# Spills of the first Fourier step: rows padded from 46 to 48, issued by ScalarE, modulation loads moved ahead

## The chip, the cores and the metric

One Trainium2 chip, 8 cores, one program on all of them and no traffic between them. The metric is the device time in microseconds (us) of the slowest core; lower is better. In the texts SP is SyncE, which here only issues DMAs, ACT is ScalarE, DVE is VectorE, PE is TensorE and POOL is GpSimd.

## The reference, cut to what matters

Two layers over 1024 latent tokens of width 1024 (16 rows of a grid 64 wide) and 256 context tokens. The even layer normalises the tokens, modulates them with `silu(c) @ ada_w`, and feeds an mLSTM branch and a 2-D Fourier mixer; the odd layer is a pooling mixer. The change touches only how the Fourier transform over time, and the loads around it, are done:

```python
mod_x = jax.nn.silu(c) @ ada_w[l] + ada_b[l]
shift_x, scale_x, gate_x = jnp.split(mod_x[:, None, :], 3, axis=-1)
hx = _rmsnorm(x, norm_g[l]) * (1 + scale_x) + shift_x
...
y = jnp.fft.fft2(ug, axes=(1, 3), norm='ortho').real
return jnp.einsum('btgc,gcd->btgd', y, fw.astype(f32)).reshape(B, T, D_B)
```

## The kernel before

Each core owns 8 of the 64 grid columns and works on a window of 23 columns (`WIN_W`), 8 to the left and 7 to the right of its own. It needs the Fourier transform over time only at the frequencies that belong to these columns. That transform is taken in two steps of 64 and 16 terms (`FA`, `FB`).

**First step, lines 853 to 855, called in TensorE's loop over `NCX + NCC` = 10 chunks.** A chunk of 128 tokens holds two residues `b2` of the time index modulo 16. For each of the 8 latent chunks:

- ScalarE takes the sums of squares of chunk i+2 (`squares`, lines 1299 and 1301), and the high part of chunk i (`x_high_of`, line 1308). The latter waits for the product i-2, since there are two buffers.
- VectorE scales chunk i+2 by its reciprocal root (`normalise`, lines 1683 and 1685).
- GpSimd takes the low part, the difference of chunk and high part (line 794; VectorE does it for chunk 0, line 1706).
- TensorE multiplies with the table `tab1` in three products per half of 512 columns, six matmuls in all, and then transposes the chunk in eight (line 917) for use later in `hx`. From chunk 4 on it also does one modulation block per chunk (`ada_block`, line 876): each block is one load of 128 rows of `ada_w` (512 KB). Four more blocks follow the loop.
- VectorE copies the product from PSUM into `st1[i % 3]` (`first_step`, line 1692). It has `DFT_M` = 92 partitions: 2 residues x 23 columns x real and imaginary part. From i = 3 on this waits for the spill of step i-3.
- ScalarE (even chunks) or VectorE (odd chunks) copies the transposed chunk into `hx` (lines 1317 and 1699).

PSUM has three places for these jobs, in the order product 0, transpose 0, product 1, and so on.

**The spills, `spill(i)`, line 600 and on, in SyncE's queue.** Step i goes to DRAM (`st1_scratch`) in two DMAs, one per residue, each of 46 partitions of 4096 bytes to 46 rows that lie 16 rows apart. SyncE waits for the copy of step i and issues both (line 605).

**SyncE's queue in this stretch** is written out by hand: the tokens with the tables between them, the two context chunks; then for each step its spill and behind it 0, 1, 1, 2, 2, 2, 2, 0 modulation loads (`load_ada`, line 597, into `NB_ADA` = 10 buffers); a wait for all spills (line 635); three reloads of spilled rows (`load_spilled`, line 615); the six modulation loads that are left, which wait for a buffer each; and the other reloads.

**Second step.** Six groups of four columns (`FG` = 6, the last with three): 128 or 96 spilled rows are reloaded into `v_raw` and split into a high part (ScalarE, line 1348) and a low part (VectorE for the first, line 1746, GpSimd for the others, line 802), and TensorE multiplies them with `tab2` in 24 matmuls. Ahead of it in ScalarE's order stand the rest of the copies into `hx` and the split of the modulation blocks 8 and 9 (line 1367); ahead of it in TensorE's order the last four of the first eight modulation blocks. What follows (projections, the mLSTM heads, the output products and the odd layer) is fed by weight tiles that SyncE loads as their places come free.

ScalarE issues DMAs already in later stages: four stores into `yb_scratch` (line 1436) and eight into `hw_scratch` (lines 1456 and 1458).

Of the kernel before, what the change touches and what calls it, by code (L numbers as in the profile page):

```python
# [36 lines left out]
WIN_W = OWN_W + max(WINDOWS) - 1  # L37
# [8 lines left out]
NCC, NCX = TC // P, T // P  # L46
ROWS_CH = P // GRID_W
DIAG = ROWS_CH * WIN_W
FB = 16
FA = T // FB  # L50
DFT_M = 2 * WIN_W * 2
C4 = 4
FG = -(-WIN_W // C4)

ADA_B, NORM_G, HEAD_G, C_VEC, CONV, G_BIAS, D_VAL = 0, 48, 64, 72, 88, 136, 137
NVEC = 139
# [104 lines left out]
def program(nc, vec_in, x_tok, ctx_tok, win_tok, ada_w, tiles, fourier_w, xw_in, scale_in, fg_in, ada_b1, tab_ident, tab1_in,  # L161
# [15 lines left out]
    with ExitStack() as stack:  # L177
        def sem(name):
            return stack.enter_context(nc.semaphore(name))
# [3 lines left out]
        def at(name, shape, dt, offset):  # L183
            return nc.alloc_sbuf_tensor_at(name, shape, dt, offset=offset)

        def size(shape):
            return -(-int(np.prod(shape[1:])) * 4 // 32) * 32
# [60 lines left out]
        x_raw = [r(f"x_raw{i}", [P, D]) for i in range(10)]  # L248
        tab1 = [r(f"tab1_{i}", [P, FB // 2, DFT_M], F32 if i == 0 else F32R) for i in range(3)]
        second = r.at  # L250
        x_hi, x_lo = [], []
        for i in range(2):
            x_hi.append(r(f"x_hi{i}", [P, D], F32R))
            x_lo.append(r(f"x_lo{i}", [P, D], F32R))
        st1 = [r(f"st1_{i}", [DFT_M, D]) for i in range(3)]
        hx = at("hx", [P, KB, TA], F32, HR + size([P, KB, TA]))
# [6 lines left out]
        NB_ADA = 10  # L263
# [129 lines left out]
        bank = [ps[i // 2][:, i % 2, :] for i in range(8)]  # L393
        st1_dram = nc.dram_tensor("st1_scratch", [FG * C4 * 2 * FB, D], F32)
        hw_dram = nc.dram_tensor("hw_scratch", [2, P, KB, NQ], F32)
# [8 lines left out]
        RT = Ring("start", sem, [p[:] for p in ps[0:3]], jobs_s)  # L404
# [103 lines left out]
        st1_spilled = [sem(f"st1_spilled{i}") for i in range(3)]  # L508
# [56 lines left out]
        def _(sp):  # L565
# [23 lines left out]
            def load_x(i):  # L589
                sp.dma_start(x_raw[i][:], x_tok[i] if i < NCX else ctx_tok[i - NCX]).then_inc(x_landed[i], 16)  # L590

            def load_ada(n):

                if n >= NB_ADA:
                    sp.wait_ge(ada_used, n - NB_ADA + 1)
                part, k = 1 - n // KB, n % KB
                sp.dma_start(ada_buf[n % NB_ADA][:], ada_w[0, k * P:(k + 1) * P, part * D:(part + 1) * D]  # L597
                             ).then_inc(ada_landed[n % NB_ADA], 16)

            def spill(i):  # L600

                RT.read(sp, ("dft", i))
                rows = st1_dram[:].rearrange("(q b) n -> b q n", b=FB)
                for b2 in range(2):
                    sp.dma_start(rows[2 * i + b2, 0:2 * WIN_W, :], st1[i % 3][b2 * 2 * WIN_W:(b2 + 1) * 2 * WIN_W, :]  # L605
                                 ).then_inc(st1_spilled[i % 3], 16)

            def load_spilled(at_g):
                if at_g == 3:
                    sp.wait_ge(v_low_first, 1)  # L610
# [13 lines left out]
            sp.dma_start(tab2[0][:], tab2_in).then_inc(c_tab2, 16)  # L624
            for i in range(NCX, NCH):
                load_x(i)
            more = 0
            for i, blocks in enumerate((0, 1, 1, 2, 2, 2, 2, 0)):

                spill(i)  # L630
                for n in range(blocks):
                    load_ada(more + n)
                more += blocks
            for i in range(3):
                sp.wait_ge(st1_spilled[i], 32 * len(range(i, NCX, 3)))
            for at_g in range(3):
# [1 line left out]
            for n in range(more, 2 * KB):  # L638
                load_ada(n)
            for at_g in range(3, FG):  # L640
                load_spilled(at_g)
# [76 lines left out]
            more = KB  # L718
# [131 lines left out]
        def _(pe):  # L850
# [48 lines left out]
            for i in range(NCX + NCC):  # L899
                if i < NCX:  # L900
# [7 lines left out]
                    for half in range(2):  # L908
                        c = slice(half * 512, half * 512 + 512)
                        ins = three(pair[0:DFT_M, half, :], tab1[1][:, i, :], tab1[2][:, i, :], x_hi[i % 2][:, c],  # L910
                                    x_lo[i % 2][:, c], True, True)
# [73 lines left out]
            for job in jobs_f:  # L985
# [11 lines left out]
                elif job[0] == "wu":  # L997
                    pe.wait_ge(xh_low, FG)
                    for ri in range(2):
# [283 lines left out]
        def _(act):  # L1283
# [26 lines left out]
            def turned(i):  # L1310

                pair = RT.wait(act, ("tr", i))
                src = pair.rearrange("p a (k t) -> p (a k) t", t=P)
                if i < NCX:
                    dst, src = X_OF(hx, i), src.rearrange("p k (b a) -> p k b a", b=2)
                    for b in range(2):
                        ins = act.activation(dst[:, :, b], src[:, :, b], ACT.Copy)
                else:
                    ins = act.activation(hx[:, :, (i - NCX) * P:(i - NCX + 1) * P], src, ACT.Copy)
                ins.then_inc(RT.out(("tr", i)), 1)  # L1320

            act.wait_ge(consts_set, 2)
            squares(0)
            act.wait_ge(c_tab1, 16)
# [3 lines left out]
            for i in range(NCX):  # L1328
                if i:
                    x_high_of(i)  # L1330
                if i >= 2 and i % 2 == 0:
                    turned(i - 2)
                squares(i + 2)
                if i == 2:
                    act.wait_ge(c_vec, 16)
                    act.activation(c_silu[:].rearrange("p s k -> p (s k)"), vec[:, C_VEC:C_VEC + 16], ACT.Silu
                                   ).then_inc(silu_c, 1)
            turned(NCX - 2)
            act.wait_ge(c_tab2, 16)
            act.activation(tab2[1][:], tab2[0][:], ACT.Copy).then_inc(tab_hi, 1)  # L1340
# [37 lines left out]
            act.activation(mod_row[0:2], flat(ps[3][0:2]), ACT.Copy).then_inc(row_read, 1)  # L1378
            for at_g in range(FG):
                if at_g == 1:  # L1380
                    xh_high_of(at_g)
                    ada_high_of(2 * KB - 1)
                if at_g + 2 < FG:
                    v_split(at_g + 2)
# [23 lines left out]
            for job in jobs_f:  # L1408
                if job[0] == "cf":
                    g = job[1]  # L1410
                    pair = RA.wait(act, job)
                    if g:
                        RA.wait(act, ("yb", g - 1))
                    act.wait_ge(xh_low, FG)
                    act.activation(cf_hi[:].rearrange("p i f d -> p i (f d)"), pair, ACT.Copy).then_inc(cf_high, 1)
# [44 lines left out]
            for h in range(HEADS):  # L1460
# [18 lines left out]
                for n in range(3):  # L1479
                    pair = RA.wait(act, ("v", h, n))  # L1480
                    a, b = V_FROM[n:n + 2]
# [94 lines left out]
            for h in range(HEADS):  # L1576
                for j in range(NCH):
                    n = h * NCH + j
# [45 lines left out]
            for step in LATE_STEPS:  # L1624
                n, g = step[0:2]
# [41 lines left out]
        def _(dve):  # L1667
# [19 lines left out]
            def first_step(i):  # L1687

                pair = RT.wait(dve, ("dft", i))
                if i >= 3:  # L1690
                    dve.wait_ge(st1_spilled[i % 3], 32 * (i // 3))
                dve.tensor_copy(st1[i % 3][:], flat(pair[0:DFT_M])).then_inc(RT.out(("dft", i)), 1)

# [593 lines left out]
def tables(core):  # L2287

    first = OWN_W * core - LEFT
    col = first + np.arange(WIN_W)  # L2290

    tab1 = np.zeros((2, FA, FB // 2, 2, WIN_W, 2))
    for i in range(FB // 2):
        for b2 in range(2):
            t = FB * np.arange(FA) + 2 * i + b2
            ang = 2 * np.pi * (np.outer(t, col) % T) / T
            tab1[b2, :, i, b2, :, 0] = np.cos(ang)
            tab1[b2, :, i, b2, :, 1] = -np.sin(ang)
    tab1 /= np.sqrt(T * DH)

    tab2 = np.zeros((C4, 2, FB, 2, GRID_H, C4))
    ang = 2 * np.pi * (np.outer(np.arange(FB), np.arange(GRID_H)) % FB) / FB
    for c in range(C4):
        tab2[c, 0, :, 0, :, c] = np.cos(ang)
        tab2[c, 1, :, 0, :, c] = np.sin(ang)
        tab2[c, 0, :, 1, :, c] = -np.sin(ang)
        tab2[c, 1, :, 1, :, c] = np.cos(ang)
    idx = np.arange(DH)
    cang = 2 * np.pi * (np.outer(idx, idx) % DH) / DH
    ccs = np.stack([np.cos(cang), np.sin(cang)]).reshape(2, 2, P, DH).transpose(2, 0, 1, 3)  # L2310
    s = np.arange(P)[:, None]
    t = (GRID_W * np.arange(ROWS_CH)[:, None] + col[None, :]).reshape(1, DIAG)
    mkf = np.concatenate([np.where(s <= t, 0.0, BIG), np.zeros((P, NW - DIAG))], axis=1)
    mkb = np.concatenate([np.zeros((P, NW - DIAG)), np.where(s >= t, 0.0, BIG)], axis=1)
    inside = (col >= 0) & (col < GRID_W)
    msel = np.where((s == t) & np.tile(inside, ROWS_CH)[None, :], 1.0, 0.0)
    seq = GRID_W * np.arange(GRID_H)[:, None]
    at = np.concatenate([(seq + col[None, :]).reshape(-1), (seq + col[0] - 1).reshape(-1), (seq + col[-1] + 1).reshape(-1)])
    wmask = np.where((at >= 0) & (at < T), 1.0, 0.0)
    cmask = np.tile(np.where(inside, 1.0, 0.0), GRID_H)  # L2320
    inv = []
    for w in WINDOWS:
        def count(n, i):
            return np.clip(i + w - w // 2, 0, n) - np.clip(i - w // 2, 0, n)
        inv.append(1.0 / np.outer(count(GRID_H, np.arange(GRID_H)), count(GRID_W, OWN_W * core + np.arange(OWN_W))).reshape(-1))
    f = lambda a: np.ascontiguousarray(a, dtype=np.float32)
    return {"tab1": f(tab1.reshape(P, FB // 2, DFT_M)), "tab2": f(tab2.reshape(P, P)), "ccs": f(ccs), "mkf": f(mkf),
            "mkb": f(mkb), "msel": f(msel), "wmask": f(wmask), "cmask": f(cmask), "inv": f(np.stack(inv)),
            "dval": np.tile(f([[np.sqrt(T / DH) if col[i] == 0 else 0.0 for i in (0, LEFT)]]), (P, 1))}
# [73 lines left out]
```

## Time and profile before

| | us |
|---|---|
| median of 3 runs | 1049.57 |
| lowest and highest of them | 1049.19 and 1113.82 |
| span of the profiled execution, slowest core (core 0) | 1046.3 |
| spans of the eight cores in it | 1035.5 to 1046.3 |
| mean granted TensorE clock of the eight cores | 0.930 to 0.942 |

The profiled execution has no time of its own in the record beside its span; the span runs from the first to the last instruction of a core, the time of a run also holds what lies around it. All rows below are of core 0. "Released by" or an arrow in brackets names what ended an engine's idle time. A granted clock of 1.00 is 2.4 GHz and 0.50 is 1.2 GHz.

### The profile page before, as it was taken

The page shows a single profiled execution, that of the slowest core. Times are in us where ns is not written, and L with a number is a line of the kernel's source. Part 1 is how long each engine was busy: PE and PEld are TensorE (multiplying, and loading weights), DVE is VectorE, ACT ScalarE, POOL GpSimd, SP SyncE. Part 2 cuts the span into 40 slices and gives each one's busy share as a digit, 9 for nine tenths or more (in the row PEclk, how much of TensorE's full clock was granted, in tenths as well). Part 3 has the DMA queues.
Part 4 walks back from the last instruction along what each step waited for, and adds up shares of the span by engine and source line. Part 5 has one row for each costly group of instructions (what it writes and reads, how often), then busy time and mean ns, then how long its engine had stood idle before and what let it go on. Part 6 is the DMA issues. An engine that isn't in the chain of part 4 may idle for free.

```text
span 1046.3 us, 14096 instructions; the slowest of 8 cores (1035.5 to 1046.3 us)
## 1 busy us (share of the span) xinstructions
PE 905.0 (86%) x4970; PEld 782.2 (75%) x4970; DVE 622.8 (60%) x699; ACT 378.8 (36%) x487; POOL 395.5 (38%) x222
## 2 busy tenths in 40 slices
PE   3662999999899999999999998988978996975875
PEld 2321689998798999999996775856946995965654
DVE  4421755552594415351246678776887666799986
ACT  7501443331213343221354271351550433643443
POOL 3300241221002133330656237264163475765454
PEclk9875769999999999999999998999989998988888
DMA  7354712222501223314651141241333575545552
GB/s 246 113 151 119 239 44 72 65 70 96 161 2 61 84 72 94 82 41 138 208 175 51 33 149 61 81 131 51 101 118 137 154 228 201 197 154 171 165 211 109
DMA packets 44844, 126.54 MB, mean 121 GB/s; under 512 B 12184, under 2 KB 16152, under 8 KB 44392
## 3 DMA queue, kind: packets, MB, share of 16 engines
q1 hardware_dynamic: 35880, 120.86, 35.8%
q10 hardware_dynamic: 8896, 4.78, 1.7%
q8 instruction: 41, 0.67, 0.3%
q14 instruction: 27, 0.22, 0.1%
HBM read 115.80 MB, written 9.83 MB: 120 GB/s over the span
## 4 chain that ended last, share of the span: by engine, by line
PE 50%; DVE 21%; DVEq 7%; DMA 6%; ACT 5%; issue 5%; SPq 4%; POOL 1%; ACTq 1%; POOLq 0%
PE ps L853 14%; PE ps L854 14%; PE ps L855 14%; SPq L597 3%; DVE acc L1677 2%; PE ps L1131 2%; DVE w_lo L493 2%; DMA st_scratch<-st 2%; DVEq L2009 2%; SPq L605 2%; PE ps L942 2%; DVE p_buf L2008 2%; DMA ada<-in_ada_w 1%; DVEq L2171 1%; ACT w_hi L1290 1%
## 5 line engine op out<-in xcount | busy, mean ns | idle before, releaser
L493 POOL TENSOR_TENSOR w_lo<-w_raw,w_hi 128x1024 fp32r<-128x1024 f32 x107 | 276.6, 2594 | 404.7 <-ACT w_hi L1290 400.5
L1290 ACT ACTIVATE w_hi<-w_raw 128x1024 fp32r<-128x1024 f32 x129 | 134.9, 1056 | 91.2 <-PE ps L855 57.3
L853 PE MATMUL ps<-h_hi,w_hi 128*128 128x512 f32 (+4 forms) x344 | 116.2, 338 | 7.2 <-POOL h_lo L844 6.8
L854 PE MATMUL ps<-h_lo,w_hi 128*128 128x512 f32 (+4 forms) x344 | 115.8, 337 | 0.0
L855 PE MATMUL ps<-h_hi,w_lo 128*128 128x512 f32 (+4 forms) x344 | 115.6, 336 | 0.0
L1131 PE MATMUL ps<-p_buf,v_tok 128*128 128x368 f32 (+7 forms) x320 | 79.9, 397 | 26.7 <-DVEq L2084 26.3
L1131 PEld LDWEIGHTS ps<-p_buf,v_tok 128*128 128x128 f32 x320 | 55.7, 200 | 56.8 <-issue 42.2
L853 PE MATMUL ps<-w_hi,h_hi 128*128 128x256 f32 x320 | 91.5, 286 | 0.0
L855 PE MATMUL ps<-w_hi,h_lo 128*128 128x256 f32 x320 | 91.1, 285 | 0.0
L854 PE MATMUL ps<-w_lo,h_hi 128*128 128x256 f32 x320 | 91.1, 285 | 0.0
L853 PE MATMUL ps<-hw,w_hi 128*128 128x368 f32 (+1 forms) x256 | 88.5, 346 | 0.6 <-issue 0.3
L854 PE MATMUL ps<-hw,w_hi 128*128 128x368 f32 (+1 forms) x256 | 85.9, 336 | 0.0
L855 PE MATMUL ps<-hw,w_lo 128*128 128x368 f32 (+1 forms) x256 | 85.7, 335 | 0.0
L853 PEld LDWEIGHTS ps<-h_hi,w_hi 128*128 128x128 f32 x344 | 66.7, 194 | 14.2 <-issue 8.1
L835 POOL TENSOR_TENSOR p_sum<-p_sum,p_buf 128x368 f32<-128x368 f32 (+7 forms) x72 | 59.4, 846 | 32.1 <-DVEq L2084 31.9
L854 PEld LDWEIGHTS ps<-h_lo,w_hi 128*128 128x128 f32 x344 | 66.6, 194 | 6.0
L855 PEld LDWEIGHTS ps<-h_hi,w_lo 128*128 128x128 f32 x344 | 66.4, 193 | 5.7
L853 PEld LDWEIGHTS ps<-w_hi,h_hi 128*128 128x128 f32 x320 | 62.1, 194 | 0.1
L854 PEld LDWEIGHTS ps<-w_lo,h_hi 128*128 128x128 f32 x320 | 62.1, 194 | 0.0
L855 PEld LDWEIGHTS ps<-w_hi,h_lo 128*128 128x128 f32 x320 | 62.0, 194 | 0.0
L1677 DVE SCALAR_TENSOR_TENSOR acc<-ada,c_silu,acc 128x1024 f32<-128x1024 f32 x28 | 51.8, 1851 | 16.5 <-DMA ada<-in_ada_w 12.7
L1138 PE MATMUL ps<-q_t,k_t 128*128 128x368 f32 x160 | 59.8, 503 | 0.0
(306 smaller groups left out, 1973.4 us busy)
## 6 DMA issues: line engine op xcount, KB each, us to landing
w_raw<-in_tiles SPq DMA_DIRECT2D x129, 512.0 KB, 4.4
ada<-in_ada_w SPq DMA_DIRECT2D x32, 512.0 KB, 4.3
ada_buf<-in_ada_w SPq DMA_DIRECT2D x16, 512.0 KB, 16.6
x_raw<-in_x_tok SPq DMA_DIRECT2D x8, 512.0 KB, 12.3
hw<-hw_scratch SPq DMA_DIRECT2D x2, 1600.0 KB, 8.0
st_scratch<-st SPq DMA_DIRECT2D x16, 184.0 KB
v_raw<-st_scratch SPq DMA_DIRECT2D x5, 512.0 KB, 7.3
win_raw<-in_win_tok SPq DMA_DIRECT2D x4, 400.0 KB
```

The costliest lines, as they stand in the source:

```text
L493: return eng.tensor_tensor(w_lo[s][:], w_raw[s][:], w_hi[s][:].bitcast(F32), ALU.subtract).then_inc(w_low[BY_DVE[b]], 1)
L597: sp.dma_start(ada_buf[n % NB_ADA][:], ada_w[0, k * P:(k + 1) * P, part * D:(part + 1) * D]).then_inc(ada_landed[n % NB_ADA], 16)
L605: sp.dma_start(rows[2 * i + b2, 0:2 * WIN_W, :], st1[i % 3][b2 * 2 * WIN_W:(b2 + 1) * 2 * WIN_W, :]).then_inc(st1_spilled[i % 3], 16)
L835: pool.tensor_tensor(p_sum[:, d, a:b], p_sum[:, d, a:b], part, ALU.add)
L853: pe.matmul(dst, ah, bh, start=start, stop=False)
L854: pe.matmul(dst, ah, bl, start=False, stop=False)
L855: return pe.matmul(dst, al, bh, start=False, stop=stop)
L942: ins = pe.matmul(pair[:, i, f * DH:(f + 1) * DH], ccs[:, f, k, i * P:(i + 1) * P], fw[g % 2][:, k, :], start=(k == 0), stop=(k == 1))
L1131: ins = pe.matmul(ps[2 + d][:, m, a:b], v_tok[h][:, j, m * P:(m + 1) * P], p_buf[n % PB][:, at_:at_ + b - a], start=(j == 0), stop=(j == N ...
L1138: ins = pe.matmul(dst[:, 0:NW], k_t[h][:, i, j * P:(j + 1) * P], q_t[:, i, :], start=(i == 0), stop=(i == 1))
L1290: act.activation(w_hi[SLOT[n]][:], w_raw[SLOT[n]][:], ACT.Copy).then_inc(w_high, 1)
L1677: ins = dve.scalar_tensor_tensor(acc[:], buf[:], col, acc[:], ALU.mult, ALU.add)
```

## The change

The width of the spilled rows is taken from the padded number of columns, `DFT_W` = 24, so that the first step has 96 output partitions, 48 per residue; the two added ones are products with zero columns of the table. The spills move from SyncE's queue into ScalarE's program: in the token loop, ScalarE issues the spill of step i-1 behind its work of step i, and the last one behind the loop. In SyncE's queue the first ten modulation loads stand right behind the token loads; the six others stay where they were.

```diff
 FB = 16
 FA = T // FB
-DFT_M = 2 * WIN_W * 2
 C4 = 4
 FG = -(-WIN_W // C4)
+
+DFT_W = FG * C4
+DFT_M = 2 * DFT_W * 2
...
-            def spill(i):
-
-                RT.read(sp, ("dft", i))
-                rows = st1_dram[:].rearrange("(q b) n -> b q n", b=FB)
-                for b2 in range(2):
-                    sp.dma_start(rows[2 * i + b2, 0:2 * WIN_W, :], st1[i % 3][b2 * 2 * WIN_W:(b2 + 1) * 2 * WIN_W, :]
-                                 ).then_inc(st1_spilled[i % 3], 16)
...
-            more = 0
-            for i, blocks in enumerate((0, 1, 1, 2, 2, 2, 2, 0)):
-
-                spill(i)
-                for n in range(blocks):
-                    load_ada(more + n)
-                more += blocks
+            more = NB_ADA
+            for n in range(more):
+                load_ada(n)
             for i in range(3):
                 sp.wait_ge(st1_spilled[i], 32 * len(range(i, NCX, 3)))
...
+            def spill(i):
+
+                RT.read(act, ("dft", i))
+                rows = st1_dram[:].rearrange("(q b) n -> b q n", b=FB)
+                for b2 in range(2):
+                    act.dma_start(rows[2 * i + b2], st1[i % 3][b2 * 2 * DFT_W:(b2 + 1) * 2 * DFT_W, :]
+                                 ).then_inc(st1_spilled[i % 3], 16)
...
+                if i:
+                    spill(i - 1)
+            spill(NCX - 1)
             turned(NCX - 2)
...
-    tab1 = np.zeros((2, FA, FB // 2, 2, WIN_W, 2))
+    tab1 = np.zeros((2, FA, FB // 2, 2, DFT_W, 2))
...
-            tab1[b2, :, i, b2, :, 0] = np.cos(ang)
-            tab1[b2, :, i, b2, :, 1] = -np.sin(ang)
+            tab1[b2, :, i, b2, 0:WIN_W, 0] = np.cos(ang)
+            tab1[b2, :, i, b2, 0:WIN_W, 1] = -np.sin(ang)
```

## Rows read from the trace of the kernel before

**Rows 1.** The page: its first line, and its chain by line.
```profile
span 1046.3 us, 14096 instructions; the slowest of 8 cores (1035.5 to 1046.3 us)
...
PE ps L853 14%; PE ps L854 14%; PE ps L855 14%; SPq L597 3%; DVE acc L1677 2%; PE ps L1131 2%; DVE w_lo L493 2%; DMA st_scratch<-st 2%; DVEq L2009 2%; SPq L605 2%; PE ps L942 2%; DVE p_buf L2008 2%; DMA ada<-in_ada_w 1%; DVEq L2171 1%; ACT w_hi L1290 1%
```

**Rows 2.** Windows: us, busy PE, PEld, DVE, ACT, POOL (instructions), clock, DMA share, GB/s.
```profile
16.00:26.00 10.00, 6.22 (x36) 4.45 (x35) 7.14 (x11) 9.84 (x15) 6.10 (x3) 1.00 0.77 257
...
24.00:35.00 11.00, 6.68 (x28) 4.60 (x28) 6.04 (x7) 9.06 (x14) 6.08 (x4) 0.84 0.44 135
...
77.00:93.50 16.50, 4.57 (x7) 0.56 (x5) 2.45 (x2) 2.12 (x2) 0.00 (x0) 0.60 0.12 50
...
100.00:110.00 10.00, 7.83 (x40) 7.73 (x40) 2.56 (x4) 5.04 (x6) 3.53 (x2) 0.50 1.00 301
110.00:120.00 10.00, 10.00 (x48) 7.79 (x48) 9.45 (x9) 5.98 (x6) 1.19 (x1) 0.58 1.02 320
```

**Rows 3.** The chain of waits: start us, us, what; PE's rows are single matmuls.
```profile
34.64 7.59 SPq L597
...
71.31 22.29 DMA st_scratch<-st
93.73 5.83 DMA v_raw<-st_scratch
...
103.04 0.21 PE ps L853
...
119.07 0.11 PE ps L853
```

**Rows 4.** The tile `st1`: what ended VectorE's idle time ahead of its copies, us, times.
```profile
  DMA st_scratch<-st: 23.0, 5
```

**Rows 5.** Windows, columns as in rows 2: the four window loads of 100 rows.
```profile
353.00:355.00 2.00, 2.00 (x19) 2.00 (x18) 1.93 (x4) 0.00 (x0) 0.00 (x0) 1.00 0.63 252
```

**Rows 6.** Timeline of ScalarE: its conversions 1, 2, 4 and 5 (start, us).
```profile
13.40 1.04 ACT L1308 ACTIVATE x_hi<-x_raw 128x1024 fp32r<-128x1024 f32 x1
...
15.76 1.04 ACT L1308 ACTIVATE x_hi<-x_raw 128x1024 fp32r<-128x1024 f32 x1
...
25.05 1.05 ACT L1308 ACTIVATE x_hi<-x_raw 128x1024 fp32r<-128x1024 f32 x1
...
29.16 1.04 ACT L1308 ACTIVATE x_hi<-x_raw 128x1024 fp32r<-128x1024 f32 x1
```

**Rows 7.** Timeline of the token loop: copy 0, product 1, transposes 1, product 3, difference 4.
```profile
15.10 1.22 DVE L1692 COPY st<-ps 92x1024 f32<-92x1024 f32 x1 [0.51 <-PE ps L855]
...
17.10 0.44 PE L853 MATMUL ps<-x_hi,tab 128*92 128x512 f32 x1 [0.72 <-POOL x_lo L794]
...
18.52 1.04 PE L917 MATMUL ps<-ident,x_raw 128*128 128x128 f32 x8
...
25.09 0.44 PE L853 MATMUL ps<-x_hi,tab 128*92 128x512 f32 x1 [2.72 <-POOL x_lo L794]
...
26.23 2.37 POOL L794 TENSOR_TENSOR x_lo<-x_raw,x_hi 128x1024 fp32r<-128x1024 f32 x1 [1.29 <-ACT x_hi L1308]
```

**Rows 8.** DMA issues by line: count, KB each, median us from issue to landing.
```profile
ada_buf<-in_ada_w SPq DMA_DIRECT2D x16, 512.0 KB, 16.6
...
yb_scratch<-yb_out ACTq DMA_DIRECT2D x4, 368.0 KB, 2.4
```

**Rows 9.** Issuing instructions by line: duration ns min/median/max, first and last start us.
```profile
L605 SPq DMA_DIRECT2D st_scratch<-st x16: 225/457/4055, 16.4 to 71.3; - x16
...
L597 SPq DMA_DIRECT2D ada_buf<-in_ada_w x16: 398/1100/7594, 20.8 to 98.9; - x16
...
L1436 ACTq DMA_DIRECT2D yb_scratch<-yb_out x4: 326/326/357, 185.7 to 255.9; - x4
```

**Rows 10.** Timeline of TensorE: a modulation block, and the second step's first matmul.
```profile
46.61 1.88 PE L876 MATMUL ps<-ada_buf,c_silu 128*2 128x512 f32 x4 [1.73 <-DMA ada_buf<-in_ada_w]
...
102.17 0.45 PE L853 MATMUL ps<-tab,v_hi 128*128 128x128 f32 x1 [20.60 <-DVE v_lo L1746]
```

## The prediction, made before the changed kernel was run

> **What bounds the kernel now.** I read the page's chain first. TensorE's split products head it, but it also holds SyncE's queue and the DMAs of `st_scratch` [rows 1], which belong to the first tenth of the run. So I read that stretch alone, in windows, and then its chain of waits.
>
> The windows show a start in which nothing is full. From 16 to 26 us ScalarE is busy 9.84 of 10 us; from then on every engine falls back, and from 77 to 93.5 us the DMA share is 0.12 at 50 GB/s, while from 100 to 110 us it is 1.00 at 301 GB/s [rows 2]. 0.12 is 2 of 16 engines. The chain says which transfer that is: SyncE's queue, with one issue of 7.59 us, then 22.29 us of waiting for the last spill to land, up to 93.73, and then the reload of the spilled rows [rows 3]; behind it stand a split by ScalarE and one by VectorE, and TensorE's second step at 102.17 [rows 10]. VectorE's copies into `st1` waited 23.0 us for earlier spills in 5 of 8 cases [rows 4]. The 16 spills, two for each of 8 steps, are 16 x 46 x 4096 B = 3.01 MB; at 50 GB/s that is 60 us, and from the first copy's end (16.3 us) [rows 7] to 93.7 there are 77. So the first 94 us are bound by the spills, and not by their bytes but by two engines carrying them. The modulation loads suffer with them: a load of 512 KB uses all engines, its share on the two full ones queues behind the spills, and SyncE's issues stall, so it took 16.6 us to land in the median [rows 8].
>
> **The padding.** Two kinds of row tell how a transfer spreads. The four window loads have 100 rows; in a stretch where little else moves the share is 0.63 at 252 GB/s: 10 of 16 engines [rows 5]. The 46-row spills show 2, the 128- and 96-row transfers around 100 us all 16 [rows 2]. 10 is the largest number up to 16 that divides 100, 2 the largest for 46; for 48 it is 16. No transfer of 48 rows is in the trace, so the bounds are 50 GB/s (as now) and 301 GB/s; I take 16 engines, as the three kinds agree, and keep the lower bound as a rival. A spill pair is then 2 x 48 x 4096 B = 0.393 MB, 1.3 us at 301 GB/s in place of 7.5 at 50. The nearest landing is the 368 KB store from ScalarE's queue in a quiet stretch, 2.4 us [rows 8]. The Trainium skill (DMA: Bandwidth & Descriptors, section "Why a DMA increments its semaphore by 16 and not by 1") says that hardware descriptor generation takes the largest k up to 16 that divides both sides' slowest dimension; the trace agrees for 100 and 46, and by it 48 gives 16, which leaves nothing for rival B below.
>
> What the padding adds: 2 zero columns per half in the table, 16 KB (0.05 us at 301 GB/s), and 4 more partitions in TensorE's output and VectorE's copy, whose time goes by the 1024 columns: nothing, with an upper bound of 4/92 of eight copies of 1.2 us, 0.4 us.
>
> **When the last spill is issued now.** With the stalls gone the start runs at the pace of its engines. ScalarE's conversion 4 starts at 25.05 us, ahead of the long stalls. From there an even step (conversion, turned copy, squares) takes 29.16 - 25.05 = 4.11 us; an odd step lacks the turned copy and takes 15.76 - 13.40 = 2.36 [rows 6]. Conversion 7 comes three steps later: 25.05 + 4.11 + 2.36 + 4.11 = 35.6. Ahead of it ScalarE now issues six spill pairs, 0 to 5. An issue on ScalarE's queue is 0.326 us and a spill's on SyncE's 0.457 in the median [rows 9]; I take 0.33, so 6 x 0.66 = 4.0. The bounds are 0.225, the shortest issue of a spill, and 4.06, the longest, which was one behind full rings.
>
> The waits added: pair i-1 waits for VectorE's copy of its step, and behind it on ScalarE stand the next conversion (GpSimd's difference waits for that), a turned copy and the squares that VectorE's next normalisation needs. But conversion i+1 already waited for TensorE's product i-1, so only the copy is new on this loop, at 1.22 us, and where ScalarE is later than the copy it is free. Pair 0 waits 0.5 us (copy ends 16.3, ScalarE is there at 15.8 [rows 6, 7]); I allow 0.7 in all. Conversion 7 at 35.6 + 4.0 + 0.7 = 40.3. Then 1.0 conversion, 2.4 GpSimd's difference, 1.4 TensorE's six products at the full clock (17.10 to 18.52), 1.2 the copy, with 0.1 ahead of each [rows 7]: 46.7. Two issues 0.7, landing 2.4: the last spill lands at 49.8 us in place of 93.7.
>
> **The moved loads.** Ten modulation loads leave SyncE right behind the tokens. The first ten never waited for a buffer, so they may. They compete with the spills: by 47 us the DMA must move tokens 5.2 MB, tables 0.5, ten loads 5.2 and seven pairs 2.8, 13.7 MB, 46 us at 301 GB/s from 1.1 us on: just done. So the last spill may find a remnant; I add 0.6 and take 50.4. TensorE needs the first at about 33 us and one per step: they land in order of issue, behind 5.7 MB, so ahead of that. SyncE's queue behind them holds only the wait for the spills; nobody waits for SyncE until then. The remaining six loads follow the reloads as before.
>
> The issues cost ScalarE, the fullest engine of the start [rows 2], 4.0 + 0.7 us that SyncE would have had free; this is in the sum, and it speaks for rival A. The Trainium skill (DMA: Bandwidth & Descriptors, section "Issuing engines are not separate DMA queues") speaks against the move too: DMAs of all issuers run on the same 16 engines, so a second issuer saves issue time only. No row here has both queues full at once; by that rule the sum would be 4.7 us better with the spills left on SyncE.
>
> **What is late next.** In the rows 8.4 us lie between the last landing and TensorE's second step (93.73 to 102.17) [rows 3, 10]. That gives 58.8. TensorE itself must be free: after product 7 (45.4 us) it has three sets of transposes and five modulation blocks. A block is four matmuls, 1.88 us with their overlap, so 1.75 from start to start, and the transposes of one step 1.04 [rows 7, 10]; 3 x 1.04 + 5 x 1.75 = 11.9, to 57.3, so it is just hidden. A 128x128 matmul goes every 0.21 us in the stretch at clock 0.50 and every 0.11 later [rows 3]: at the low clock the same work takes 24, to 69. The clock is 1.00 in 16 to 26 us and 0.84 from 24 to 35 [rows 2], behind a pause of 2.7 us of TensorE [rows 7]; the new start has such a pause in step 3 and then a block per step of about 5 us: I expect it mostly at 2.4 GHz and add 1.0 us. Then a gain: before, TensorE had stood still for 20.6 us ahead of 102.17 and began the second step at half clock. Now it comes straight from work. From 102 to about 117 there are 15 us at half clock, of which 7.5 could go; but the loads keep the DMA full until 120 and VectorE is nearly full from 110 [rows 2], so I take a third, 2.5.
>
> **Sum.** 50.4 - 93.7 = -43.3; +1.0; -2.5: -44.8. Behind this point every wait is for a use or a landing, so the rest shifts as a block. Span 1046.3 - 44.8 = 1001.5. The page gives the span alone; the median of the runs is 3.3 us above it (1049.57), taken as what lies around it: 1004.8, so 1005.
>
> **Rivals.**
> A, the new bound is ScalarE's issues or a cold TensorE. If an issue costs 1.10, the median of the modulation loads' on SyncE [rows 9], 14 issues ahead of the last pair and its own two add 12; if TensorE stays at the low clock, it is free at 69 and not 59, 10 more. Either gives 1015 to 1017. For: ScalarE is full from 16 to 26 us, and ten loads fill the rings. Against: the rings filled because two of them drained at 25 GB/s each.
> B, the change doesn't do what it says: 48 rows still use two engines. Then 3.15 MB at 50 GB/s is 63 us from 16.3, plus the two engines' share of ten loads, 0.66 MB and 13 us: landed at 92, as now: about 1050. The 100-row loads speak against.
> C, the gain is given back at a later wait, as for weights: about 1035. Against: every later load waits for a use, not a time.
> D, slower: ScalarE's issues block behind SyncE's backlog in a shared place, at ScalarE's dispatch in the token loop. At 7.59 us each, the longest issue [rows 9], 16 issues cost 16 x 7.26 = 116 more: 1005 + 116 = 1121. It decides from about 4.4 us an issue (16 x 4.1 = 66 us over the forecast is 2% above now); at 1.1 it is rival A. Against: ScalarE's own issues show 0.33 to 0.36 [rows 9]; but none was made beside a full SyncE queue.
>
> **Chances.** Forecast 0.70, A 0.20, B 0.05, C 0.03, D 0.02. A measurement tells about 2% from no change: faster 0.90 (forecast and A), same 0.08 (B and C, whose 1035 is 1.4% down), slower 0.02. Range: lower end with issues of 0.225 (-1.5) and all of the half-clock gain (-5), 998; upper end over rival A, 1018.
>
> **What would show it.** Right: spills on ScalarE's queue landing in 2 to 5 us; no DMA share of 0.12 in the start; VectorE's copies not waiting for spills; last spill landed near 50 us, second step near 59 at the full clock. Wrong: issues over 1 us in ScalarE's stream (A, D); a share of 0.12 again (B); a start 45 us shorter with a later stage longer (C).

## The result and the profile after

| | before | after |
|---|---|---|
| median, us | 1049.38 | 999.60 |
| span of the profiled execution, slowest core | 1046.3 | 996.4 |
| last spill landed (SyncE's first reload), core 0 | 93.7 | 51.3 |
| TensorE's second step begins, core 0 | 102.2 | 59.9 |
| from the last spill's landing to the end, core 0 | 952.6 | 945.1 |

The ratio of the times is 0.9535, with a 95% interval of 0.9507 to 0.9564: 49.8 us or 4.7% faster. The forecast was 1005 us, with 998 to 1018 as its range. In some executions of any of these kernels the cores of one die show a lower clock and take some per cent longer (1061.89 us after, 1113.82 before); the medians in us include them and the ratios leave them out, so the runs below are best compared by their ratios.

The page of the changed kernel, first line and chain by line. SyncE's issues, 3% and 2% of it before, and `st_scratch` are gone [rows 1]:
```profile
span 996.4 us, 14096 instructions; the slowest of 8 cores (986.8 to 996.4 us)
...
PE ps L843 15%; PE ps L844 14%; PE ps L845 14%; PE ps L1121 3%; DVE acc L1678 3%; DVE w_lo L495 2%; DVEq L2010 2%; PE ps L1128 2%; DVEq L2172 1%; DMA ada_buf<-in_ada_w 1%; DVE pool_b L2200 1%; DMA ada<-in_ada_w 1%; DVE p_buf L2009 1%; PE ps L932 1%; DVE dn L2029 1%
```
Its windows over the start; columns as in [rows 2]. The share of 0.12 is nowhere; the DMA is full or nearly so until 46 us and then half idle, so the ten loads are through, or almost, when the last spill leaves at 48.3. The clock is 1.00 in all of these rows, where it was 0.84 from 24 to 35 and 0.50 from 100 to 110, in the second step:
```profile
16.00:26.00 10.00, 5.24 (x31) 3.70 (x29) 7.18 (x9) 8.79 (x15) 5.69 (x3) 1.00 1.00 331
26.00:36.00 10.00, 7.07 (x34) 4.20 (x35) 6.62 (x10) 7.57 (x12) 5.71 (x3) 1.00 1.01 323
36.00:46.00 10.00, 9.30 (x41) 4.71 (x40) 6.01 (x9) 6.51 (x10) 4.74 (x2) 1.00 0.89 304
46.00:51.00 5.00, 3.21 (x15) 1.27 (x14) 3.00 (x3) 1.99 (x3) 0.00 (x0) 1.00 0.48 143
...
62.00:72.00 10.00, 10.00 (x78) 7.91 (x78) 7.92 (x10) 8.49 (x9) 2.39 (x1) 1.00 0.99 297
```
Its chain of waits around the last spill (start us, us, what), to be read against [rows 3]: the copy of the last product at 46.70, the last pair's landing in 2.87 us in place of 22.29, and then a new longest wait, a modulation load of 13.34 us.
```profile
46.70 1.23 DVE st L1693
...
48.34 2.87 DMA st_scratch<-st
...
55.84 13.34 DMA ada_buf<-in_ada_w
...
69.32 1.07 ACT ada_hi L1368
```
The tiles `st1` and `st_scratch`: what VectorE's copies waited for (us, times), ScalarE's issues (ns min/median/max) and the landing. VectorE waits for TensorE alone, where it had waited 23.0 us for spills [rows 4]:
```profile
L1317 ACTq DMA_DIRECT2D st_scratch<-st x16: 308/404/1166, 16.8 to 48.3; - x16
...
  PE ps L845: 4.6, 4
...
DMA to landing us min/median/max: 2.6/6.7/8.7
```
ScalarE's conversion 7; TensorE's last transposes and modulation blocks with the second step's first matmul right behind them, without a pause, where there was one of 20.60 us [rows 10]; and VectorE's low part of the first reloaded rows, which was ready at 58.4 us, before TensorE was:
```profile
41.21 1.07 ACT L1298 ACTIVATE x_hi<-x_raw 128x1024 fp32r<-128x1024 f32 x1 [0.75 <-issue]
...
51.02 1.94 PE L907 MATMUL ps<-ident,x_raw 128*128 128x128 f32 x16 [1.81 <-ACT hx L1307]
...
55.46 4.45 PE L866 MATMUL ps<-ada_buf,c_silu 128*2 128x512 f32 x10
59.85 0.33 PE L843 MATMUL ps<-tab,v_hi 128*128 128x128 f32 x1
...
57.21 1.23 DVE L1747 TENSOR_TENSOR v_lo<-v_raw,v_hi 128x1024 fp32r<-128x1024 f32 x1
```
When like instructions of core 0 are set side by side, the lead of the changed kernel is 42.3 us at the start of the second step, 48.0 at the conversion of `xh` that was at 118 us, 49.7 from 185 to 256 us, 51.1 from 293 to 486, 50.6 at 752, 51.4 around 1000 and 49.9 at the end. So the gain is made in two places, ahead of the last spill's landing (42.4) and within the second step (some 6 to 7); later stages add up to 1.7 us and have given it back by the end.

### The profile page after: what moved, and what is told of

It reads as the page before. It is cut to its first block, busy times and chain, and to the rows that moved or that the text cites. A ratio compares the mean times of both kernels' runs of the same rounds, so it can differ in the third digit from the quotient of the medians.

```text
span 996.4 us, 14096 instructions; the slowest of 8 cores (986.8 to 996.4 us)
## 1 busy us (share of the span) xinstructions
PE 885.4 (89%) x4970; PEld 771.2 (77%) x4970; DVE 623.2 (63%) x699; ACT 378.5 (38%) x487; POOL 392.2 (39%) x222
## 4 chain that ended last, share of the span: by engine, by line
PE 51%; DVE 23%; DVEq 7%; ACT 5%; issue 5%; DMA 4%; ACTq 1%; POOL 1%; SPq 1%; POOLq 0%
PE ps L843 15%; PE ps L844 14%; PE ps L845 14%; PE ps L1121 3%; DVE acc L1678 3%; DVE w_lo L495 2%; DVEq L2010 2%; PE ps L1128 2%; DVEq L2172 1%; DMA ada_buf<-in_ada_w 1%; DVE pool_b L2200 1%; DMA ada<-in_ada_w 1%; DVE p_buf L2009 1%; PE ps L932 1%; DVE dn L2029 1%
## 5 line engine op out<-in xcount | busy, mean ns | idle before, releaser
L1121 PEld LDWEIGHTS ps<-p_buf,v_tok 128*128 128x128 f32 x320 | 54.9, 198 | 58.8 <-issue 44.3
```

Source lines behind the costliest of these rows:

```text
L1121: ins = pe.matmul(ps[2 + d][:, m, a:b], v_tok[h][:, j, m * P:(m + 1) * P], p_buf[n % PB][:, at_:at_ + b - a], start=(j == 0), stop=(j == N ...
```

## The experiments

Each was timed against the kernel before; the full change is 0.9535. Landings and spans below are those of the slowest core of the profiled execution, unless a core is named.

**Padding alone, and the split without padding.** Padding alone keeps SyncE's program of before and takes only `DFT_W`. The other leaves the 46 rows and splits the transfer (left out here are the waits for spills, whose counts double):
```diff
-sp.dma_start(rows[2 * i + b2, 0:2 * WIN_W, :], st1[i % 3][b2 * 2 * WIN_W:(b2 + 1) * 2 * WIN_W, :]
-             ).then_inc(st1_spilled[i % 3], 16)
+at_p = b2 * 2 * WIN_W
+for lo, hi in ((0, 32), (32, 2 * WIN_W)):
+    sp.dma_start(rows[2 * i + b2, lo:hi, :], st1[i % 3][at_p + lo:at_p + hi, :]
+                 ).then_inc(st1_spilled[i % 3], 16)
```


> Rows padded to 48, but the spills stay in SyncE's queue and the modulation loads stay between them, as before. Theory (the spread over the engines is the whole gain): last spill landed at 47 to 51 us, 995 to 1000 us, up to 5 us better than the full change, since ScalarE is spared 16 issues of 0.40 us and the waits for the copies. Rival (the moves carry a share): SyncE's issues of spills stall behind those of loads, copies into st1 wait, 1005 to 1020 us.

> The kernel before, rows of 46 unpadded, each spill of 46 rows issued as two DMAs of 32 and 14 rows (16 and 14 engines by the divisor theory). Theory: as padding alone, 995 to 1001 us. Rival (the padding helps through something else, such as the size or place of the rows in DRAM): 1040 to 1050 us.

Measured: padding alone 1009.9 us, ratio 0.9623 (0.9597 to 0.9649); 32 and 14 rows unpadded 1008.1, 0.9609 (0.9593 to 0.9625). So four fifths of the gain need neither the padding as such nor a moved instruction, only a spread over more engines. But both expectations, 995 to 1001 us, missed by 7 to 10 us. Nor did the rival's mechanism come, though its range did: with padding alone no issue of a spill on the slowest core took more than 0.69 us, and VectorE's copies there waited for TensorE alone. Padding alone, chain of waits, and TensorE's timeline at the second step:
```profile
45.76 7.36 DMA st_scratch<-st
53.24 4.53 DMA v_raw<-st_scratch
```
```profile
60.38 0.44 PE L855 MATMUL ps<-tab,v_hi 128*128 128x128 f32 x1 [4.92 <-DVE v_lo L1756]
```
The last spill is issued 2.6 us earlier than in the full change (ScalarE is indeed relieved) but takes 7.36 us to land, with two modulation loads issued just ahead of it, at 42.17. And TensorE, earlier with its blocks too, pauses 4.92 us and takes the second step at half clock (0.50 from 62 to 72 us): from the landing to the end it is 954.5 us, against 945.1. The second loss is the larger one, as the runs below show.

**The moves without the padding.** The full change with `DFT_W = WIN_W` and the spill cut to `rows[2 * i + b2, 0:2 * DFT_W, :]`.

> The full change with rows of 46 in place of 48: ScalarE issues, ten loads ahead. Theory: still 2 engines at 50 GB/s, 60 us of spills and the loads' share behind them, last spill landed at 88 to 95 us, 1042 to 1052 us. Rival (issuer and order of the loads matter): below 1030 us.

Measured: 1048.4 us, 0.9989 (0.9979 to 1.0000), last spill landed at 92.9. Both lie in the expected range. Without the spread the moves are worth nothing. Its window, columns as above:
```profile
72.00:82.00 10.00, 6.34 (x24) 3.78 (x25) 5.26 (x9) 5.22 (x8) 0.00 (x0) 0.68 0.13 52
```

**47 rows.** The full change with `rows[2 * i + b2, 0:47, :]`, the 48th row left out.

> The full change, but of the 48 rows only 47 are spilled (the last one is a zero row that nobody reads). Theory (the number of engines is the largest divisor up to 16): 47 is prime, so one engine at 25 GB/s, 3.08 MB in 123 us, last spill landed near 140 to 150 us, 1090 to 1110 us, slower than before the change. Rival (the rows are dealt out evenly over engines, or 46 was a special case): as the full change, 999 us, or as 46 rows, 1049.

Measured: 1107.6 us, 1.0555 (1.0525 to 1.0586), last spill landed at 153.8 (expected 140 to 150). One row less of 48 costs 108 us, and one row more than 46 makes the kernel slower than before. The window shows one sixteenth of the DMA at half the rate of the 46-row spills:
```profile
57.00:62.00 5.00, 4.49 (x15) 3.27 (x16) 2.75 (x4) 0.88 (x3) 0.36 (x1) 0.50 0.06 26
```
It also shows rival D's slope: ScalarE's issues, with its own earlier spills still on that one engine, took 6.07 us in the median and 12.74 at most:
```profile
L1317 ACTq DMA_DIRECT2D st_scratch<-st x16: 205/6069/12741, 16.6 to 119.4; - x16
```

**The loads put back.** The full change, but in SyncE's queue each step's copy is waited for and 0, 1, 1, 2, 2, 2, 2, 0 loads are issued, as before.
```diff
-            more = NB_ADA
-            for n in range(more):
-                load_ada(n)
+            more = 0
+            for i, blocks in enumerate((0, 1, 1, 2, 2, 2, 2, 0)):
+                RT.read(sp, ("dft", i))
+                for n in range(blocks):
+                    load_ada(more + n)
+                more += blocks
```


> The full change, but the modulation loads stay spaced as before: SyncE waits for each step's copy and then issues 0, 1, 1, 2, 2, 2, 2, 0 of them. Theory: the loads land ahead of TensorE's blocks anyway, 998 to 1002 us, as the full change. Rival (loads ahead are needed): TensorE waits for blocks, idles and loses clock, 1004 to 1012 us.

Measured: 1003.1 us, 0.9562 (0.9547 to 0.9576). The interval overlaps the full change's, so the 3.5 us between the medians, which lie between theory and rival, are not certain. But the trace has most of them: the last spill took 5.65 us to land (2.87), at 53.2. What the loads ahead buy is not TensorE's blocks but a DMA that is nearly empty beside the last spill.

This run differs from padding alone only in who issues the spills, and so splits the change. Each figure is the mean of the eight cores of the profiled execution, in us; a core counts as at full clock when the first 12 us of its second step were at 1.00:

| | last spill landed | TensorE's last block ended | second step began | landing to end | cores at full clock |
|---|---|---|---|---|---|
| padding alone | 53.0 | 55.0 | 60.0 | 948.7 | 0 |
| loads put back | 53.5 | 59.4 | 60.7 | 941.6 | 7 |
| full change | 50.9 | 59.4 | 59.4 | 941.4 | 8 |

Giving the spills to ScalarE does not land the last one earlier. It makes TensorE 4.4 us later with its blocks, since TensorE waits for ScalarE's conversions and copies; with the issues doubled, further down, they end at 66.6. So TensorE pauses 0 to 3.0 us in place of 3.8 to 5.5 ahead of the second step, and seven cores run it at 1.00. That is worth some 7 us. The moved loads then land the last spill about 2.7 us earlier.

**SyncE as issuer behind the loads.** The full change with the loop over `spill(i)` back in SyncE's queue, behind the ten loads.

> The full change, but with SyncE issuing the spills behind the ten loads. Theory (only issue time and what stands ahead of a spill matter): SyncE is held by the loads until 26 us, so the spills of steps 0 and 1 leave late and VectorE's copy 3 may wait 1 to 3 us, but ScalarE is spared its issues: last spill lands at 48 to 51 us, 996 to 1003 us. Rival (a separate issuer is needed): above 1005 us.

Measured: 1013.5 us, 0.9624 (0.9572 to 0.9677), last spill landed at 62.5, in the rival's range. I had priced the time in which SyncE is held and not the place behind the loads. From the landing to the end it is as good as the full change (939.3 us in the mean of the cores, all at 1.00), so the loss is in the landing alone. Chain of waits, and what VectorE's copies waited for (us, times):
```profile
22.18 18.18 DMA st_scratch<-st
...
59.23 0.30 SPq L607
59.57 2.82 DMA st_scratch<-st
```
```profile
  DMA st_scratch<-st: 14.7, 1
```
The first spill's second half left at 22.18 us and landed 18.18 later, behind ten loads, 5.2 MB, in the same queue; copy 3 waited 14.7 us for it. In the full change, beside the same loads but in ScalarE's queue, no spill of any core took more than 9.0 us. The Trainium skill (DMA: Bandwidth & Descriptors, section "Queues, rings and completion order") says that each DMA engine takes turns between the queues it has work for; the trace agrees, 9.0 us against 18.18.

**SyncE as issuer, loads early.** Padding alone with the loads spaced 3, 2, 2, 2, 1, 0, 0, 0, and the same with 20 transposes more, whose result is not used, ahead of the second step:
```diff
             RT.all_read(pe)
+            for n in range(20):
+                pe.transpose(ps[2][:, 0, 0:P], x_raw[9][:, 0:P], ident[:])
             pe.wait_ge(tab_lo, 2)
```


> Padding alone again (SyncE issues the spills), but the ten modulation loads stand earlier between them: 3, 2, 2, 2, 1, 0, 0, 0. Theory (padding alone lost 10 us because two loads stood ahead of the last spill, which took 7.4 us to land in place of 2.9, and because TensorE then idled 5 us and went into the second step at half clock): last spill lands at 48 to 50 us, 996 to 1002 us, the lower end if the second step is at full clock. Rival (SyncE as issuer is what costs): 1006 to 1011 us as padding alone.

> The kernel with the loads early between SyncE's spills, and 20 more transposes (2.2 us, their result is not used) between TensorE's last modulation block and the second step. Theory: TensorE's pause ahead of the second step is closed, the step runs at 2.4 GHz, 993 to 998 us, no slower than without them, and 5 to 7 us faster if that one ran at half clock. Rival (the pause does not matter): 1 to 2 us slower than without them.

Measured: 1008.2 us, 0.9562 (0.9440 to 0.9684), and 1003.5 us, 0.9539 (0.9476 to 0.9602), where 996 to 1002 and 993 to 998 were expected. The intervals are wide and both hold the full change's ratio, so neither is shown to be better or worse than it, and the times do not show what the transposes are worth. The landings are as the theory has them: 48.5 to 50.0 us on all cores of the first, against 50.1 to 51.4 in the full change, so SyncE as issuer costs nothing at the landing where no load is in flight with the last spill. The pause is closed by the transposes: all eight cores take the second step at 1.00, while six of the eight paused without them, 1.1 to 2.6 us, and five of these ran it at 0.53 to 0.60.

**The issues doubled.** The full change with each spill of 48 rows as 32 and 16 rows; the same bytes, by the same rule on 16 engines each, 32 issues in place of 16.

> The full change with each spill of 48 rows as two DMAs of 32 and 16 rows (16 engines each), so ScalarE issues 32 in place of 16; bytes unchanged. Theory (ScalarE's issues stand on the path of the start): 14 more issues of 0.40 us ahead of the last pair and 2 more of its own, 5 to 7 us later, 1004 to 1007 us. Rival (they are hidden under waits for other engines): within 2 us of the full change, 998 to 1002 us.

Measured: 1008.4 us, 0.9617 (0.9583 to 0.9652), 8.8 us over the full change and 1.4 over the expected range; last spill landed at 58.6, 7.3 later. ScalarE's issues stand on the path of the start. At 0.44 us in the median, 16 more are 7.1:
```profile
L1319 ACTq DMA_DIRECT2D st_scratch<-st x32: 308/442/1694, 16.7 to 56.5; - x32
```

**Four more loads ahead.** The full change with `more = NB_ADA + 4`.

> The full change with 14 in place of 10 modulation loads ahead of the wait for the spills (the last four wait for their buffers, the last near 48 us). Theory (behind the last spill the chain goes through the landing of modulation loads, 13.3 us): those four land while the DMA is idle from 46 to 51 us, 2 to 5 us less than the full change, 995 to 998 us. Rival (the second step is bound by VectorE or the reloads): within 1 us of the full change.

Measured: 1009.6 us, 0.9607 (0.9558 to 0.9656), 10 us slower than the full change. Chain of waits, and the second step's first matmul:
```profile
47.80 7.51 DMA st_scratch<-st
55.43 6.04 DMA v_raw<-st_scratch
```
```profile
64.09 0.45 PE L843 MATMUL ps<-tab,v_hi 128*128 128x128 f32 x1 [4.64 <-DVE v_lo L1747]
```
The expectation, 995 to 998 us, missed. The four loads were in flight with the last spill, which landed 4.1 us later than in the full change though they were on SyncE's queue and it was on ScalarE's; then the pause of 4.64 us, and half clock. The 13.34 us of the chain's modulation load were not to be had this way. It confirms what padding alone showed, and that a queue of its own does not spare a spill the loads beside it.

**TensorE kept at work in the kernel before.** 80 and then 175 transposes more in the 20 us of TensorE's wait, as in the diff above; nothing else changed.

> The kernel before with 80 more transposes (their result is not used) in the time in which TensorE waits for the last spill, so that the second step starts from work. Theory (the part of the gain that I sized at 2.5 us and that came out near 6 is TensorE's clock): the second step at 2.4 GHz, 5 to 7 us less than before, 1043 to 1045 us. Rival (that part has another cause, such as VectorE or the loads): no change within 1.5 us, or slower by the added work.

> The kernel before with 175 transposes in TensorE's wait for the last spill, in place of the 80 that ended 11.3 us ahead of the second step: at 0.11 us each they end near 100.5 us. Theory (TensorE that comes straight from work takes the second step at 2.4 GHz, which is worth about 7 us): 1041 to 1044 us, though up to 2 us of it may go where the transposes run past the landing. Rival (the missing part of the gain is not the clock): 1048 to 1052 us.

Measured: 80 transposes 1048.4 us, 0.9993 (0.9977 to 1.0010); 175 of them 1044.2, 0.9918 (0.9887 to 0.9949). The first did not do what it was meant for: the transposes ran at full clock, ended at 89.9, and TensorE paused 11.3 us again. In the second the cores differ, and that is the best evidence. Windows over the first 12 us of the second step, core 0, to which the transposes reached without a pause, and core 6, which paused 1.75 us:
```profile
99.00:111.00 12.00, 12.00 (x96) 9.86 (x95) 7.97 (x10) 8.54 (x9) 3.48 (x2) 1.00 0.99 288
```
```profile
102.00:114.00 12.00, 12.00 (x61) 10.66 (x61) 6.28 (x8) 6.22 (x7) 4.73 (x2) 0.53 1.01 303
```
96 matmuls against 61, DMA full in both. From the last spill's landing to its end, in us:
```
core                 0      1      2      3      4      5      6      7
kernel before    952.6  948.1  947.8  949.7  943.4  949.4  944.6  951.2
175 transposes   937.9  948.2  940.6  941.1  940.2  937.0  949.6  937.2
clock of step     1.00   0.54   1.00   1.00   1.00   1.00   0.53   1.00
full change      945.1  935.7  944.5  943.8  941.0  940.5  937.0  943.9
```
The six cores at full clock took 3.2 to 14.7 us less than before, 10.0 in the mean; cores 1 and 6, which ran at half clock, took 0.1 and 5.0 more. Within this one execution the means are 939.0 us for the six and 948.9 for the two. Between executions a few us are open: with 80 transposes all cores ran the step at 0.50 and their mean was 944.6, against 948.4 before. The slowest core of all was core 6, so the kernel's time shows only part of it.

## Why the prediction was right, point by point

The forecast of 1005 was 5.4 us high and its range held. The first step below is right as it stands; one term of the sum was sized at a third of what it was worth; two misses cancelled; and the price of the moved issuer had the wrong sign.

- **What bounds the start: two engines under the spills.** Shown. 46 rows with both moves made are as slow as before (0.9989), 48 rows are fast, 47 rows run at 26 GB/s, and 46 rows cut into 32 and 14 are fast without padding. Rival B is out. By the rule that the prediction takes from the Trainium skill (DMA: Bandwidth & Descriptors, section "Why a DMA increments its semaphore by 16 and not by 1"), the largest number up to 16 that divides, 47 gives one engine; the trace agrees, with a share of 0.06.
- **When the last spill is issued.** ScalarE's conversion 7 was put at 40.3 us and began at 41.2; the last copy at 46.7 for its end and ended at 47.9. An issue is 0.404 us in the median, not 0.33, and the first steps were about a microsecond later. The landing, 2.4 + 0.6, was 2.87. Together 51.3 against 50.4: -42.4 for -43.3. The sign "landing in 2 to 5 us" held for this last pair alone: the 16 spills took 6.7 us in the median and 8.7 at most, beside the loads, and with three buffers no copy waited for them.
- **What is late next.** TensorE's blocks were put just ahead of the second step, at 57.3 with 1.0 allowed on top against 58.8; they ended at 59.85 and the step followed at once. Product 7 was about a microsecond later than forecast, and the sum had no wait behind it, where TensorE waited 1.81 us for ScalarE's copy into `hx`. The reloaded rows were split and ready at 58.4, so it was TensorE and not the reload that opened the second step, on seven of the eight cores without any idle time. Core 0 kept the clock of 1.00 despite a pause of 3.09 us in step 3; six other cores had 0.66 to 0.84 from 26 to 36 us, and all eight 1.00 from 36 to 46, with no later landing (50.1 to 51.4 us). The price of 1.0 for a slower clock was not due. That the second step began 42.3 us earlier, as the sum had it (-43.3 + 1.0), and that 8.5 us lie between landing and step as in the rows (8.4), is luck: other terms than those foreseen add up to it. The same lateness of TensorE closed the pause.
- **The term that was mis-sized: the clock of the second step.** I took a third, 2.5, of the 7.5 us that half clock costs there, since the DMA was full and VectorE nearly so. The whole was to be had: 952.6 - 945.1 = 7.5 us on core 0, 6.9 in the mean of the eight (948.4 to 941.4), and the transposes in the kernel before gave 10.0 in the mean of six cores. Most other runs agree: with the second step near half clock on all cores the mean from landing to end is 947.2 to 948.7 us (padding alone, 32 and 14 rows, 46 rows, 47 rows, four more loads) and with it at 1.00 on all 939.3 to 943.9 (full change, issues doubled, SyncE behind the loads); only the 80 transposes, 944.6 at half clock, fall between. A full DMA was no bound, since it stayed full at either clock while TensorE did 96 matmuls or 61. With -42.4 and -7.5 the span moves by 49.9, which is what it did; the forecast had -44.8.
- **The moved loads and the issuer: the step that failed.** I priced ScalarE's issues at 4.7 us and wrote that with the spills left on SyncE the sum would be that much better. The cost is real (16 more issues: 7.3 us at the landing), but padding alone is 10 us slower, not 5 faster. I left out two things. A spill lands late beside loads in flight: the last one took 7.36 us behind two loads on its own queue, 5.65 and 7.51 with loads on the other queue, and 2.87 when they were through. And a ScalarE that is later makes TensorE later, so that it comes to the second step from work: that is 7.2 of the 9.4 us between padding alone and the full change in the means of the cores, and the landing is the other 2.2. I had not foreseen it; the move paid by luck. That the issuer's own queue lets a spill pass the loads is seen in the first spill alone, 9.0 us at most against 18.2 behind ten loads.
- **Rivals.** A did not come, as the issues stayed at 0.40 and TensorE was at full clock on all cores from 36 to 46 us and in the second step; its slope was shown by doubling them. C did not: the lead stays between 49 and 51.5 us through all later stages. D did not, though its mechanism exists: with 47 rows ScalarE's issues took 6.07 us in the median. That was behind ScalarE's own spills on one engine; beside SyncE's ten pending loads they took 0.3 to 1.3.

Two things stay open. Why the lead moves between 49.2 and 51.4 us in later stages was not tried. And the spills from SyncE with early loads and a closed pause (0.9539) may be equal to the full change or some us to either side; the interval (0.9476 to 0.9602) does not tell.

## What to carry to other kernels

Read the DMA share of a quiet stretch as a number of engines: 0.12, 0.06 and 0.63 were two, one and ten engines, for transfers of 46, 47 and 100 rows, and a split into 32 and 14 rows did as much as the padding. The transfer that the next stage waits for is priced with all that is in flight with it, on its own queue and on the other, and what is prefetched early must be through by then, or be left for later. Where a stall ends just ahead of a stretch of TensorE work, price that stretch at both clocks, and see whether the engine comes to it from work or from a pause; finishing its earlier work sooner can cost more than it saves, as with padding alone.

## What was not expected of the hardware

- Two queues beside each other: with ten loads of 512 KB pending on SyncE's queue, spills on ScalarE's landed in 9.0 us at most, while on SyncE's own queue the first one took 18.2. But the last spill on ScalarE's queue took 5.65 to 7.51 us where loads were in flight, and 2.87 where they were not.
- An issue on ScalarE's queue costs 0.31 to 1.34 us there, 0.40 in the median, and a pair 0.78 to 0.88 mostly, more than the 0.33 of the later stores.
- TensorE's clock after short pauses went both ways. In the kernel before with 175 transposes cores 1 and 6 paused 1.70 and 1.75 us and ran the second step at 0.54 and 0.53, core 2 paused 0.28 and ran at 1.00; with the loads put back a core paused 1.49 us and ran at 1.00, and with SyncE as issuer and the loads early one paused 2.03 us and ran at 1.00. The length of the pause alone does not settle it.
